# Prompt attention in a hybrid decoder step: paired map scores, fp32r masks, three score banks, and decode's first page groups loaded there

## The edit

- `score` sends out both maps of a head together: the two score matmuls first (rows 0 to 63 and 64 to 127 of the array), then the two mask matmuls.
- The mask matmul reads fp32r copies of the identity and the causal mask, which GpSimd makes once.
- There are three score banks in place of two, and one bank for transposes in place of two; a transpose group waits for the copy of the group before it.
- The guest begins two steps earlier and yields a few times more.
- The page table and the first two page groups of decode (of 64) are loaded on the SP queue within the prompt's attention, into buffers that outlive it; decode's masks are made by GpSimd there too. Decode skips both.

```diff
+RING, EARLY = 4, 2
@@ Blocks.pe / act / dve
-        for _ in range(4):
+        for _ in range(7):
             yield
         pe.wait_ge(self.normed, 1)
...
+def load_group(nc, d, k, sp, m, a, b, wait=None):
+
+    _, pages = nc.values_load_multi_w_load_instructions(
+        k.page_rows[0:1, 4 * m:4 * m + 4], engines=[mybir.EngineType.SP],
+        min_val=0, max_val=d.cache_b.shape[0] - 1)
+    if wait is not None:
+        sp.wait_ge(*wait)
+    for i in range(4):
+        sp.dma_start(a[:, i, :], d.cache_a[bass.ds(pages[i], 1), :, :]
+                     .rearrange("a p n -> p (a n)")).then_inc(k.a_loaded[m % RING], 16)
+    for i in range(4):
+        sp.dma_start(b[:, i, :], d.cache_b[bass.ds(pages[i], 1), :, 256:512]
+                     .rearrange("a p n -> p (a n)")).then_inc(k.b_loaded[m % RING], 16)
+
+def decode_masks(pool, k, zeroed, made):
+    hot, late, both, four = k.hot, k.late, k.both, k.four
+    for v in (hot, late, k.late_w, both, four):
+        pool.memset(v[:], 0.0).then_inc(zeroed, 1)
...
@@ prompt_attend
-    GUEST_FROM = 18
+    GUEST_FROM = 16
-        scores = [s.ps(f"scores{i}", [P, 512]) for i in range(2)]
-        tp = [s.ps(f"tp{i}", [P, 4, P]) for i in range(2)]
+        scores = [s.ps(f"scores{i}", [P, 512]) for i in range(3)]
+        tp = s.ps("tp", [P, 4, P])
+        one = s.sb("one", [P, P], F32R)
+        late = s.sb("late", [P, P], F32R)
...
                 for c in range(NSEC):
                     t, sec = c // 3, c % 3
+                    if c in (4, 6):
+                        m = (c - 4) // 2
+                        load_group(nc, d, k, sp, m, k.early_a[:, m, :, :], k.early_b[:, m, :, :])
                     sp.wait_ge(finished, c + 1)
...
+                pool.tensor_copy(late[:], k.causal[:]).then_inc(made, 1)
+                pool.tensor_copy(one[:], k.ident[:]).then_inc(made, 1)
+                decode_masks(pool, k, c_zeroed, c_made)
                 blocks.pool(pool)
...
                 def score(u):
-                    t, sec, kc, qc, p0, _ = units[u]
-                    kn = DC if sec == 0 else P
+
+                    t, sec, _, _, _, _ = units[u]
                     n = P * (t + 1)
+                    pair = (u, u + 1) if sec == 0 else (u,)
                     if u % 16 == 0:
                         pe.wait_ge(row_copied, NQ * (TURNS.index(t) + 1))
-                    if u >= 2:
-                        pe.wait_ge(exped, u - 1)
-                    pe.matmul(scores[u % 2][:, 0:n], k.attT[p0:p0 + kn, qc, P * t:P * t + P],
-                              k.attT[p0:p0 + kn, kc, 0:n], start=True, stop=False)
-                    pe.matmul(scores[u % 2][:, n - P:n], k.ident[:], k.causal[:], start=False,
-                              stop=True).then_inc(scored, 1)
+                    if pair[-1] >= 3:
+                        pe.wait_ge(exped, pair[-1] - 2)
+                    for x in pair:
+                        _, _, kc, qc, p0, _ = units[x]
+                        kn = P // len(pair)
+                        pe.matmul(scores[x % 3][:, 0:n], k.attT[p0:p0 + kn, qc, P * t:P * t + P],
+                                  k.attT[p0:p0 + kn, kc, 0:n], start=True, stop=False)
+                    for x in pair:
+                        pe.matmul(scores[x % 3][:, n - P:n], one[:], late[:], start=False, stop=True).then_inc(scored, 1)
+                    return len(pair)
...
-                    if i >= 2:
-                        pe.wait_ge(copied, i - 1)
+                    if i:
+                        pe.wait_ge(copied, i)
                     for b in range(t + 1):
-                        last = pe.transpose(tp[i % 2][:, b, :], src[:, P * b:P * b + P], k.ident[:])
+                        last = pe.transpose(tp[:, b, :], src[:, P * b:P * b + P], k.ident[:])
...
@@ decode_attend
-                sp.dma_start(table[:], d.page_table.rearrange("(a b) n -> a (b n)", a=1)).then_inc(table_loaded, 16)
-                sp.wait_ge(table_loaded, 16)
                 for n, (b, what, p) in enumerate(steps):
                     if what == "page":
                         m = b * NG + p
+                        if m < EARLY:
+                            continue
...
-            @block.gpsimd
-            def _(pool):
-                for v in (hot, late, late_w, both, four):
-                    pool.memset(v[:], 0.0).then_inc(zeroed, 1)
...
-                pe.wait_ge(made, 12)
                 pe.matmul(sa[0][:, 0:DB * NS + 4], hot[0:4, 0, :], late[0:4, 0:DB * NS + 4], start=True, stop=True)
```

More of the change, by code:

```diff
@@ L860, in act @@
                        scale=1.0 / HEAD).then_inc(self.rooted, 1)
-        for _ in range(5):
+        for _ in range(8):
             yield
@@ L907, in dve @@
                           ALU.mult).then_inc(self.normed, 1)
-        yield
-        yield
+        for _ in range(5):
+            yield
         dve.wait_ge(self.turned, 1)
@@ new lines, in decode_masks @@
+def decode_masks(pool, k, zeroed, made):
+    hot, late, both, four = k.hot, k.late, k.both, k.four
+    for v in (hot, late, k.late_w, both, four):
+        pool.memset(v[:], 0.0).then_inc(zeroed, 1)
+    pool.wait_ge(zeroed, 5)
+    pool.affine_select(out=hot[0:4, 0, :].rearrange("p (a t) -> p a t", t=4),
+                       in_=hot[0:4, 0, :].rearrange("p (a t) -> p a t", t=4),
+                       compare_op=ALU.not_equal, fill=1.0, base=0, pattern=[[0, 32], [-1, 4]],
+                       channel_multiplier=1).then_inc(made, 1)
+    pool.affine_select(out=hot[:, 1, :].rearrange("p (a t) -> p a t", t=8),
+                       in_=hot[:, 1, :].rearrange("p (a t) -> p a t", t=8),
+                       compare_op=ALU.not_equal, fill=1.0, base=0, pattern=[[0, 16], [-1, 8]],
+                       channel_multiplier=1).then_inc(made, 1)
+    v = late[0:4, 0:DB * NS].rearrange("p (b n) -> p b n", b=DB)
+    pool.affine_select(out=v, in_=v, compare_op=ALU.is_ge, fill=NEG, base=0,
+                       pattern=[[4, DB], [-1, NS]], channel_multiplier=1).then_inc(made, 1)
+    pool.wait_ge(made, 3)
+    pool.affine_select(out=v, in_=v, compare_op=ALU.is_ge, fill=NEG, base=0,
+                       pattern=[[-4, DB], [1, NS]], channel_multiplier=0).then_inc(made, 1)
+    v = late[0:4, DB * NS:DB * NS + 4]
+    pool.affine_select(out=v, in_=v, compare_op=ALU.is_gt, fill=NEG, base=0,
+                       pattern=[[1, 4]], channel_multiplier=-1).then_inc(made, 1)
+    v = late[:, DB * NS + 4:DB * NS + 5]
+    pool.affine_select(out=v, in_=v, compare_op=ALU.is_gt, fill=1.0, base=4,
+                       pattern=[[0, 1]], channel_multiplier=-1).then_inc(made, 1)
+    v = both[:].rearrange("p (h t) -> p h t", t=4)
+    for c in range(2):
+        pool.affine_select(out=v, in_=v, compare_op=ALU.not_equal, fill=1.0, base=-4 * c,
+                           pattern=[[-32, HA], [-1, 4]], channel_multiplier=1).then_inc(made, 1)
+        pool.wait_ge(made, 7 + c)
+    for i in range(4):
+        pool.affine_select(out=four[:], in_=four[:], compare_op=ALU.not_equal, fill=1.0, base=-32 * i,
+                           pattern=[[-1, 16]], channel_multiplier=1).then_inc(made, 1)
+        pool.wait_ge(made, 9 + i)
@@ L1024, in prompt_attend @@
         kept = s.sem("kept")
+        table_loaded = s.sem("table_loaded")
+        c_zeroed = s.sem("c_zeroed")
+        c_made = s.sem("c_made")
         NA = [sum(1 for v in pvs[:i] if v[2] == 0) for i in range(NV + 1)]
@@ L1036, in _ @@
                         sp.dma_start(tile(t)[0:rows, c0:c1], d.proj[r0:r0 + rows, c0:c1]).then_inc(rows_loaded[2 * t + x], 16)
+                sp.dma_start(k.page_rows[:], d.page_table.rearrange("(a b) n -> a (b n)", a=1)).then_inc(table_loaded, 16)
                 for t in TURNS:
@@ L1047, in _ @@
                     sp.dma_start(d.win_s[b, WIN - DT:WIN, :], k.rows_s[DT * b:DT * b + DT, T_KW:TW]).then_inc(kept, 16)
+                sp.wait_ge(table_loaded, 16)
                 for c in range(NSEC):
                     t, sec = c // 3, c % 3
+                    if c in (4, 6):
+                        m = (c - 4) // 2
+                        load_group(nc, d, k, sp, m, k.early_a[:, m, :, :], k.early_b[:, m, :, :])
                     sp.wait_ge(finished, c + 1)
@@ L1121, in _ @@
                 guest = blocks.pe(pe)
-                pe.wait_ge(made, 3)
+                pe.wait_ge(made, 5)
                 done = 0
@@ L1128, in _ @@
                         while done <= min(pvs[i][0] + 1, NU - 1):
-                            score(done)
-                            done += 1
+                            done += score(done)
                     if 1 <= i <= NV:
@@ L1150, in exp @@
                         act.wait_ge(weighted, sum(1 for v in pvs if v[2] == 0 and v[0] <= u - 5))
-                    act.activation(e[:, u % 6, 0:n], scores[u % 2][:, 0:n], ACT.Exp, bias=nm[:, u:u + 1],
+                    act.activation(e[:, u % 6, 0:n], scores[u % 3][:, 0:n], ACT.Exp, bias=nm[:, u:u + 1],
```

(52 more changed lines are left out.)

## The program it belongs to

```python
def diff_attention(q, k, v, q_pos, k_pos, lam):
    scale = DQ_A ** -0.5                       # DQ_A = 64, two maps to a head of 128
    def block(qb, pos):
        s = jnp.einsum('bqhcd,bkhcd->bchqk', qb, kf) * scale
        p = masked_softmax(s, k_pos[None, :] <= pos[:, None])
        w = p[:, 0] - lam * p[:, 1]
        return jnp.einsum('bhqk,bkhv->bqhv', w, vf)
    return map_query_blocks(block, q, q_pos)

past = (cache_a_kv[l][page_table].reshape(db, past_len, 2, H_A, HEAD),
        cache_b_kv[l][page_table].reshape(db, past_len, 4, DH_B), ...)
```

## Where the time went without the edit

| what | value |
|---|---|
| time before, median of 3 runs (lowest to highest) | 1940.76 us (1933.43 to 1948.42) |
| profiled execution's own time / its span | 1934.36 us / 1932.7 us |
| mean granted TensorE clock, whole span | 0.939 |
| TensorE matmul busy, share of the span | 1707.2 us, 88% |
| first score matmul / last value matmul's end of the prompt's attention | 998.8 us / 1176.8 us |
| first transpose of decode's pages | 1191.76 us |
| one page's loads in decode | 512 KB (`da_pa`) and 128 KB (`da_pb`); a group is four pages |

### Profiler output for the unedited kernel

How to read it: one execution, slowest core, us unless ns; L and a number is a source line. 1 busy time by engine, 2 the same in 40 slices (tenths; PEclk the granted TensorE clock), 3 DMA queues, 4 the chain that set the end, 5 groups by cost and what they waited for, 6 DMA issues and landing times. The chain is left out here.

```text
span 1932.7 us, 39138 instructions
## 1 busy us (share of the span) xinstructions
PE 1707.2 (88%) x14961; PEld 1314.2 (68%) x14961; DVE 811.4 (42%) x1592; ACT 587.2 (30%) x1353; POOL 100.5 (5%) x164
## 2 busy tenths in 40 slices
PE   6999999998998899999978996888888888369998
PEld 5888888777777677777656864666666666157776
DVE  4222222442374433334436444455555665375221
ACT  3322112221132222212124112455444555262110
POOL 3000000250000000000010000000000000020000
PEclk9999999999999999999979767999999999779999
DMA  7465555784331322242353115999999999182343
GB/s 205 155 198 187 173 181 169 234 285 141 118 111 66 111 89 66 82 121 75 110 202 112 34 39 201 374 377 388 383 362 374 381 385 379 60 321 85 118 162 113
DMA packets 218112, 373.28 MB, mean 193 GB/s; under 512 B 41917, under 2 KB 122254, under 8 KB 216614
## 3 DMA queue, kind: packets, MB, share of 16 engines
q1 hardware_dynamic: 214390, 359.24, 54.4%
q0 software_dynamic: 3248, 9.44, 1.5%
q10 hardware_dynamic: 288, 2.10, 0.3%
HBM read 334.27 MB, written 40.69 MB: 194 GB/s over the span
## 5 line engine op out<-in xcount | busy, mean ns | idle before, releaser
L368 PE MATMUL pj_ps<-pj_whi,pj_xhi 128*128 128x512 f32 (+1 forms) x1024 | 415.2, 406 | 6.2 <-PEq L84 5.9
L369 PE MATMUL pj_ps<-pj_wlo,pj_xhi 128*128 128x512 f32 (+1 forms) x1024 | 400.7, 391 | 0.0
L370 PE MATMUL pj_ps<-pj_whi,pj_xlo 128*128 128x512 f32 (+1 forms) x1024 | 399.5, 390 | 0.0
L286 DVE TENSOR_TENSOR pj_wlo<-pj_w,pj_whi 128x1024 fp32r<-128x1024 f32 (+1 forms) x128 | 154.2, 1205 | 458.7 <-ACT pj_whi L244 456.7
L244 ACT ACTIVATE pj_whi<-pj_w 128x1024 fp32r<-128x1024 f32 (+1 forms) x128 | 132.4, 1035 | 518.5 <-DMA pj_w<-in_w_in 518.3
L368 PEld LDWEIGHTS pj_ps<-pj_whi,pj_xhi 128*128 128x128 f32 x1024 | 197.0, 192 | 66.3 <-issue 29.9
L370 PEld LDWEIGHTS pj_ps<-pj_whi,pj_xlo 128*128 128x128 f32 x1024 | 196.7, 192 | 40.4
L369 PEld LDWEIGHTS pj_ps<-pj_wlo,pj_xhi 128*128 128x128 f32 x1024 | 197.3, 193 | 34.1
L1572 ACT ACTIVATE da_kT<-da_tp 128x512 f32<-128x512 f32 x200 | 119.2, 596 | 175.1 <-PE da_tp L1452 175.1
L1452 PE MATMUL da_tp<-all_ident,da_pa 128*128 128x128 f32 x1024 | 144.5, 285 | 29.5 <-DMA da_pa<-in_cache_a_kv 28.2
L1452 PEld LDWEIGHTS da_tp<-all_ident,da_pa 128*128 128x128 f32 x1024 | 114.5, 144 | 50.3 <-DMA da_pa<-in_cache_a_kv 34.2
(11 more groups left out here) (521 smaller groups left out, 2242.3 us busy)
## 6 DMA issues: line engine op xcount, KB each, us to landing
da_pa<-in_cache_a_kv SPq DMA_DIRECT2D x256, 512.0 KB, 6.9
pj_w<-in_w_in SPq DMA_DIRECT2D x120, 512.0 KB, 4.7
px_pages<-in_cache_b_kv SPq DMA_DIRECT2D x256, 128.0 KB, 2.5
da_pb<-in_cache_b_kv SPq DMA_DIRECT2D x256, 128.0 KB, 7.1
ou_w<-in_w_out SPq DMA_DIRECT2D x32, 512.0 KB, 4.4
proj<-pj_out SPq DMA_DIRECT2D x52, 256.0 KB, 5.5
da_pw<-in_state_b_win SPq DMA_DIRECT2D x8, 512.0 KB, 7.8
ou_att<-o_att SPq DMA_DIRECT2D x4, 1024.0 KB, 8.7
```

Of the source, the lines that this page charges most:

```text
L286: dve.tensor_tensor(self.wlo[:, r, :, 0:n], self.w[:, r, :, 0:n], self.whi[:, r, :, 0:n], ALU.subtract).then_inc(self.wlo_ready, 1)
L368: pe.matmul(acc, hi, high, start=kc == 0, stop=False)
L369: pe.matmul(acc, hi, low, start=False, stop=False)
L370: last = pe.matmul(acc, lo, high, start=False, stop=kc == KC - 1)
```

## On the chip

The edit saved 1.6% of the run time.

The changed kernel took 1904.44 us (median of four runs, 1898.06 to 1914.80) beside 1938.0 us for the kernel before; the ratio is 0.984, 95% interval 0.9803 to 0.9877, so about 31 us (1.6%) faster. The profiled execution is the slowest of the four, 1914.8 us with a span of 1913.1 us; its first score matmul comes 9.3 us later than before (1008.1 against 998.8 us), in the input projection, which the change does not touch.

What follows compares the result with a forecast made beforehand. It took TensorE, at a wandering clock, to limit most of the prompt's attention and loads to limit decode; 10 us for masks, 4 for pairing and 15 for decode's begin sum to 29 us less; predicted 1912 us, range 1886 to 1936.

Steps and rivals of the forecast that it cites:

- its term: Prompt's attention: a head's two maps, widest forms busy 25.0 us together, overlap only partly; 4 us less.
- The masks' term: Prompt's attention: fp32r masks need one record instead of two, about halving 33.9 us of TensorE; 10 us less.
- The third bank and the single transpose bank are zero: Prompt's attention: the changed bank counts cost or gain nothing, as the value matmul already waits for the same copy.
- Decode's term: Decode's begin: waits of 9.58 us for masks and 4.16 us for the first page vanish; 15 us less lasts.
- what lasts is the DMA term: Decode: loads stay the limit, so two early page groups, 5.2 MB at 366 GB/s, save 14 us.
- The other side: Prompt's stretch: lighter TensorE waits more, clock falls to 0.50, some 40 us more; about 1965 us; slower by over 1%: 0.08.

## Review

### Why the prediction was right in sum and wrong in its terms

The forecast was 29 us less, in three terms: 10 us for the fp32r masks, 4 us for the pairing, 15 us for decode's early loads. Measured were about 31 us (ratio 0.984). Undone one at a time in the changed kernel, the pairing was worth 19 us, the masks about 6 us and decode's part about 7 us, the last two not clear of the noise. These figures do not add up, as pairing and masks depend on each other: undone together they were worth 17 us (0.993 against 0.984), beside the 14 us forecast. Decode's 7 us stand beside 15, and some 6 us lie in no term. That the sum came so near is luck: errors in both directions cancelled.

**The main cause is the pairing, and its term failed.** I held that the two maps can overlap only partly, since each map's two records follow each other, and counted 4 us. With the pairing undone alone the kernel took 0.994 of the time before (0.991 to 0.997), with it 0.984: 0.010 of 1938 us, or 19 us, the largest part of the 31. With float32 masks on either side the pairing was worth 12 us (1918.46 against 1906.14 us). With the pair kept but a mask matmul between the two maps it took 0.9937 (0.9909 to 0.9965). So it is the two 64-row matmuls standing next to each other that matters, and they overlap wholly: the 64x256 form, at 428 ns a record both ways, is busy 2.8 us paired and 5.6 us apart, and four 64x512 records take 1.13 us paired where two take 1.12 us apart. The Trainium skill says, in "TensorEngine Tiling (Array Packing)", Key Properties, that different tiles of the array can load weights and multiply in parallel; the trace agrees, at 2.8 against 5.6 us.

**The masks' term had the right mechanism and too large a size.** One record instead of two did come, and TensorE's work fell. Weighing TensorE's busy time in the stretch by its mean granted clock gives an estimate of its work at full clock: 168.73 x 0.78 = 131.6 us before, 157.92 x 0.84 = 132.7 us with pairing and masks both undone, 146.42 x 0.85 = 124.5 us with fp32r masks alone, 136.52 x 0.88 = 120.1 us with pairing alone, 136.21 x 0.82 = 111.7 us with both. By this estimate the masks take 8 us of work away and the pairing 12 to 13. But by time the masks brought 6 us beside the pairing (0.9873 against 0.984, intervals overlapping), and none without it: 1918.75 against 1918.46 us, ten runs each. So whether the lighter masks save any time is not resolved. Without the pairing the whole span's granted clock had its median at 0.942 instead of 0.946; as an estimate, 0.004 of 1918 us is 7.7 us. With the pairing, in four runs each, the two medians were 0.9485 and 0.952, again lower with fp32r masks. The masks' lighter work went with a lower clock. That the one made the other is argued, not shown. The paired kernels have the higher clock of each two, by about 0.006; how much of the pairing's time came by the clock was not divided.

**"The third bank and the single transpose bank are zero" is open.** I argued that the value matmul waits for the same copy anyway. Transposes now wait 9.9 us for VectorE's copies, a wait the trace before does not have; whether it lengthens the stretch was not tried. The kernel with pairing and masks undone was still at 0.993 (0.9904 to 0.9956), and about 0.004 of the 0.007 is decode's part; what is left, some 6 us, is not clear of the noise and was not divided between banks, guest and the rest.

**Decode's term failed at the step "what lasts is the DMA term, because decode stays limited by loads".** Both waits at its begin, for GpSimd's masks and for the first page, did vanish, and decode's first transpose came 9.3 us sooner behind the prompt; but 4.0 us of that were given back behind it. I took a DMA share of 1.00 at 366 GB/s for the rate that the loads can have, so that 5.2 MB fewer would end 14 us sooner. Decode took 467.4 to 471.2 us in five kernels with the early loads and 476.1 and 477.4 us in two without, so 5 to 10 us, not 15. Nor was 366 GB/s the rate that the loads can have: in stretches of 100 to 140 us in decode's middle the kernel before moved 383, 370 and 382 GB/s and the changed kernel 369, 385 and 369. What held the loads back was the ring of four buffers: the fifth group could not go out before the first had been multiplied, and the transfers fell to 130 GB/s for 4 us. With a fifth buffer added to the changed kernel and nothing else, decode took 451.4 us at 392 GB/s in its middle and the kernel 0.9762 of the time before. TensorE's waits for pages in decode were 28.2 us before the change, 22.3 us after it and 8.4 us with the fifth buffer. The Trainium skill says in "Trainium Kernel Development and Optimization", Best Practices, that consistent bubbles can mean that SBUF or PSUM ran out; TensorE's repeated waits for pages, 14 with four buffers and 10 shorter ones with five, agree.

**The other side, a clock that falls to 0.50 over most of the prompt's stretch and eats the gains, did not come.** In the profiled runs the stretch's clock was 0.82 beside 0.78 before, and TensorE's added idle time was 11.5 us of the 32.5 us that it was less busy.

### What to carry to other kernels

Two matmuls that use half of the array's rows each are worth sending out back to back, with nothing of full height between them: order alone was worth 1% of the kernel here. A DMA share of 1.00 is no proof that a stage is limited by the memory's rate: look at when a load that reuses a buffer goes out, and try one more buffer as well as moving loads ahead: here the buffer brought the kernel from 0.984 to 0.9762, the early loads, not clear of the noise, from 0.9878 to 0.984. And where the granted clock wanders, judge an edit by repeated times, or, as an estimate of the work, by busy time weighed with the clock, not by the length of a stretch in one trace.

### What the runs showed of the hardware that was not expected

- Two 64-row float32 matmuls overlapped wholly although each is two records: 2.8 us busy for sixteen records of 428 ns mean, against 5.6 us one after the other. With one 128-row matmul between them they did not overlap (5.6 us).
- Ten runs of one and the same kernel, the changed one with the pairing undone, differed by 26 us, and the span's mean granted clock with them: 1909.26 us at 0.947 and 1935.72 us at 0.935. One stretch of nearly the same work, 124.5 and 124.7 us by busy time times clock (146.42 x 0.85, 159.93 x 0.78), was 158.2 us long with the pairing undone and 177.0 us with a mask matmul between the two maps.
- The same queue moved 361 GB/s through decode with four buffers and 376 GB/s with five, at DMA shares of 0.97 and 1.00.
